# Reordered first gates and output products in one attention, and a down projection laid out as [tokens, features]

### What is the reference?

```python
def fox_attention(h, norm_g, w_in, b_f, q_gain, k_gain, w_out):
    xn = rms_norm(h, norm_g)
    q, k, v, f_logit, o_gate = jnp.split(xn @ w_in, [D, 2 * D, 3 * D, 3 * D + H], axis=-1)
    ...                                   # 16 heads of 64; scores with a decay, causal softmax, values
    o = o * jax.nn.sigmoid(o_gate)
    return o @ w_out

def swiglu(u, w_gate, w_up, w_down):      # 1024 -> 2816 -> 1024
    return (jax.nn.silu(u @ w_gate) * (u @ w_up)) @ w_down

def sublayer(h, i, fn, resid_w):
    u = rms_norm_2(h, norm_pre[l, i]) * (1.0 + scale) + shift
    return h + resid_w * gate * rms_norm_2(fn(u), norm_post[l, i])

h = sublayer(h, 2, lambda u: swiglu(u, ffn2_w_gate[l], ffn2_w_up[l], ffn2_w_down[l]), 0.5)   # the end
```

### Which lines change?

In the attention, the first half of the gates' first unit and the first value turn go ahead of the first scores, and the other turns and the gates' second half are put in another order, with other banks. In the last pair, 33 of the products of `fox_out`'s first unit go between the pair's steps, 3 more ahead of the last values, and the rest of that unit right behind them; `gemm("fox_out", ..., resume=True)` begins with the second unit. The last down projection has the hidden activations as stationary operand (128 tokens) and the weights as moving operand (512 features), in eleven units of two tiles of hidden features; four banks collect [tokens, features]. The transposes of the residual and a spread of the gains over the partitions go between its units; the norm's sum is taken by ScalarE along the row, and the store goes out in four parts.

```diff
-TURN_BANK = (6, 7, 2, 6, 2, 7)
+TURN_BANK = (2, 6, 7, 2, 2, 2)
...
-        ("glu2_down", UNIT_MAX, [plain(rows("ffn2_w_down_2"), 0, KD, P)]),
+        ("glu2_down", UNIT, [plain(rows("ffn2_w_down_2"), 0, 12, 0)]),
...  sync
+            for u in range(KF // 2):
+                sp.wait_ge(lo_ready, down + u + 1)
+                sp.dma_start(raw[u % 2][:, 0:UNIT].rearrange("p (k m) -> p k m", m=D), down_w[:, 2 * u:2 * u + 2, :]).then_inc(raw_landed[u % 2], 16)
+            for n in range(4):
+                half = slice(n % 2 * 512, (n % 2 + 1) * 512)
+                sp.wait_ge(out_ready, n + 1)
+                sp.dma_start(out[n // 2 * P:(n // 2 + 1) * P, half], y_tok[:, n // 2, half]).then_inc(out_stored, 16)
...  scalar
+            values_half(0)
             row_exps(0)
             tail_exps(0)
-            values_half(0)
             values_half(2)
...
+            for u in range(2, KF // 2):
+                split_hi((down + u) // 2, u % 2, UNIT)
+                if u == 2:
+                    row_copy(0, 1)
+                    row_copy(1, 3)
+                if u == 4:
+                    row_copy(2, 5)
+            for n in range(4):
+                act.wait_ge(out_done, n + 1)
+                nc.scalar.activation(y_tok[:, n // 2, n % 2 * 512:(n % 2 + 1) * 512], ps[:, n, :], ACT.Square, accum_out=y_sums[:, n:n + 1]).then_inc(out_summed, 1)
+                if n % 2:
+                    t = n // 2
+                    act.wait_ge(y_added, t + 1)
+                    steps.done(nc.scalar.activation(y_rstd[:, t:t + 1], y_sums[:, 2 * t:2 * t + 1], ACT.Ln, bias=eps_col, scale=1.0 / D))
+                    steps.wait()
+                    nc.scalar.activation(y_rstd[:, t:t + 1], y_rstd[:, t:t + 1], ACT.Exp, scale=-0.5).then_inc(norm_rstd, 1)
...  vector
+            gate_out(0)
             row_maxes(0)
             tail_maxes(0)
             values_half(1)
+            values_half(3)
             inverse_diagonals(0)
             tail_diagonal(0)
-            gate_out(0)
-            values_half(3)
-            values_half(5)
...
-            post(9, 9)
+            for n in range(4):
+                t, half = n // 2, slice(n % 2 * 512, (n % 2 + 1) * 512)
+                dve.wait_ge(out_summed, n + 1)
+                if n % 2:
+                    V.tensor_tensor(y_sums[:, 2 * t:2 * t + 1], y_sums[:, 2 * t:2 * t + 1], y_sums[:, n:n + 1], ALU.add).then_inc(y_added, 1)
+                steps.done(V.tensor_tensor(y_tok[:, t, half], ps[:, n, :], gain_rows[:, half], ALU.mult))
+                if n % 2:
+                    steps.wait()
+                    dve.wait_ge(norm_rstd, 10 + t)
+                    for half in (slice(0, 512), slice(512, 1024)):
+                        V.scalar_tensor_tensor(out=y_tok[:, t, half], in0=y_tok[:, t, half], scalar=y_rstd[:, t:t + 1], in1=h_tok[:, t, half],
+                                               op0=ALU.mult, op1=ALU.add).then_inc(out_ready, 1)
...  tensor
+            def first_out(m, kts):
+                hi, lo = (w[0][:, 0:UNIT].rearrange("p (k m) -> p k m", m=UNIT_W) for w in (w_hi, w_lo))
+                for kt in kts:
+                    pe.wait_ge(fox_xl, kt + 1)
+                    for i, (w, x) in enumerate(((hi, kt), (hi, KD + kt), (lo, kt))):
+                        ins = T_.matmul(ps[:, m, 0:L], w[:, kt, m * P:(m + 1) * P], proj1_r[:, x, :], start=(kt == 0 and i == 0), stop=(kt == KD - 1 and i == 2))
+                return ins
+
+            gates_half(0)
+            turn_half(0)
             scores_of(0)
             tail_scores_of(0)
-            turn_half(0)
             turn_half(1)
             turn_half(2)
-            gates_half(0)
             pe.wait_ge(v_by_act, 1)
             turn_half(3)
+            gates_half(1)
+            pe.wait_ge(v_by_dve, 2)
+            turn_half(4)
             pe.wait_ge(v_by_act, 2)
-            turn_half(4)
-            pe.wait_ge(v_by_dve, 1)
-            turn_half(5)
-            gates_half(1)
-            pe.wait_ge(v_by_dve, 3)
             turn_probs(0)
             turn_tail(0)
             for j in range(1, PAIRS):
                 scores_of(j)
...
                 if j + 1 < PAIRS:
                     gates_half(j + 1)
+                else:
+                    pe.wait_ge(lo_ready, OUT + 3)
+                    pe.wait_ge(gate_taken, 4)
+                    first_out(0, range(5))
                 values_of(j - 1)
+                if j + 1 == PAIRS:
+                    evacuated(pe, GATES + 3)
+                    first_out(1, range(6))
                 turn_probs(j)
                 if j % 2 == 0:
                     turn_tail(j // 2)
+            first_out(0, range(5, 6))
             values_of(PAIRS - 1)
+            for kts in (range(6, 7), range(7, KD)):
+                for m in range(2):
+                    ins = first_out(m, kts)
+            ins.then_inc(unit_done, 1)
...
+            def down_products(u, kt, t, n):
+                hi, lo = (w[u % 2][:, 0:UNIT].rearrange("p (k m) -> p k m", m=D) for w in (w_hi, w_lo))
+                k, half, tokens = 2 * u + kt, slice(n * 512, (n + 1) * 512), slice(t * P, (t + 1) * P)
+                for i, (g, w) in enumerate(((g_hi, hi), (g_hi, lo), (g_lo, hi))):
+                    ins = T_.matmul(ps[:, 2 * t + n, :], g[:, k, tokens], w[:, kt, half], start=(k == 0 and i == 0), stop=(k == KF - 1 and i == 2))
+                return ins
+
+            for s in range(2):
+                pe.wait_ge(banks_free[s], down // 2 + 1)
+            for u in range(KF // 2 - 1):
+                pe.wait_ge(lo_ready, down + u + 3)
+                for kt in range(2):
+                    pe.wait_ge(g_lo_ready, 11 * 3 + u + 1)
+                    for t in range(2):
+                        for n in range(2):
+                            ins = down_products(u, kt, t, n)
+                ins.then_inc(unit_done, 1)
+                if u == 0:
+                    pe.wait_ge(mod_read, 6)
+                    for t in range(2):
+                        for n in range(2):
+                            turn_rows(t, n)          # four transposes of h2 each
+                if u == 2:
+                    pe.wait_ge(mod_set, 7)
+                    pe.wait_ge(out_by_act, 2)
+                    spread_gains(0)                  # four products of mod_g with the identity each
+                    pe.wait_ge(out_by_dve, 2)
+                    spread_gains(1)
+            u = KF // 2 - 1
+            pe.wait_ge(lo_ready, down + u + 3)
+            for t in range(2):
+                for n in range(2):
+                    for kt in range(2):
+                        ins = down_products(u, kt, t, n)
+                    ins.then_inc(out_done, 1)
```

More of the change, by code:

```diff
@@ L169, in build_program @@
     ADA_CHAIN = 6
-    SQ_ADDED = {"ffn1_down": 0, "glu1_down": KD, "mix_out": 2 * KD, "glu2_down": 2 * KD + 2}
-    TILE_SQ = {"ffn1_down": 0, "glu1_down": KD, "mix_out": 2 * KD, "glu2_down": 2 * KD + KD // 2}
+    SQ_ADDED = {"ffn1_down": 0, "glu1_down": KD, "mix_out": 2 * KD}
+    TILE_SQ = {"ffn1_down": 0, "glu1_down": KD, "mix_out": 2 * KD}
     ctx = ExitStack()
@@ L299, in build_program @@
         ada_acc, ada_sum = (region(proj_mem, 32 * L + 2 * P * i, 2 * P) for i in range(2))
-        y_tok = region(scratch, 0, 2, D)
         def small_cols(at, n):
             return small[:, at:at + n]
+        y_tok = region(proj_mem, 2304, 2, D)
+        h_tok = region(proj_mem, 4480, 2, D)
+        gain_rows = region(proj_mem, 6656, D)
+        y_sums, y_rstd = small_cols(160, 4), small_cols(164, 2)
         eps_col, one_col, b_f = small_cols(0, 1), small_cols(1, 1), small_cols(2, 1)
@@ L377, in build_program @@
                              "da_ln", "da_rstd_ready", "da_scaled", "da_xh", "da_xl"))
-        out_turned, out_first, out_second = sem("out_turned"), sem("out_first"), sem("out_second")
+        out_turned, out_by_act, out_by_dve, out_done, out_summed, out_ready, y_added = (
+            sem(n) for n in ("out_turned", "out_by_act", "out_by_dve", "out_done", "out_summed", "out_ready", "y_added"))
         merge_hi, merge_lo = sem("merge_hi"), sem("merge_lo")
@@ L408, in stream @@
                         load_pair(GEMMS[name], seg, it)
-            for name in order:
+            for name in order[:-1]:
                 stream(name)
[L412 to L417, removed]
+            down_w, down = rows("ffn2_w_down_2"), GEMMS["glu2_down"]["first"]
+            for u in range(KF // 2):
[5 more added lines that the diff above has]
+                sp.dma_start(out[n // 2 * P:(n // 2 + 1) * P, half], y_tok[:, n // 2, half]).then_inc(out_stored, 16)
+            sp.wait_ge(out_stored, 64)
         @block.scalar
@@ L837, in glu2 @@
                 act.preload_act_table_set(LN_EXP)
-                gemm("glu2_down", tile_squares(1))
             first_half_hi("glu1_up")
@@ L997, in _, with row_copy @@
             glu2()
[L998 to L1001, removed]
```

(87 more changed lines are left out.)

### Where does the old version spend its time?

How to read it: one execution, slowest core, us unless ns; L and a number is a source line. 1 busy time by engine, 2 the same in 40 slices (tenths; PEclk the granted TensorE clock), 3 DMA queues, 4 the chain that set the end, 5 groups by cost and what they waited for, 6 DMA issues and landing times.

```text
span 1452.6 us, 29201 instructions
## 1 busy us (share of the span) xinstructions
PE 1368.9 (94%) x11670; PEld 1322.3 (91%) x11670; DVE 986.3 (68%) x1346; ACT 618.9 (43%) x663; POOL 76.2 (5%) x107
## 2 busy tenths in 40 slices
PE   7989989999999898999998999997999988899997
PEld 5988789999999887999998999997998878899997
DVE  5764558888567764888866777776784346786654
ACT  4263435444344244544433444434334453544432
POOL 3000000000001000000000011100120000000000
PEclk9999989999999999999999999999999999999998
DMA  6641145566856323555677688984673234475671
GB/s 199 205 143 59 59 148 172 173 195 190 225 171 203 118 89 117 176 192 182 195 202 210 203 260 263 285 232 145 217 242 115 88 117 145 148 233 188 197 186 61
DMA packets 263418, 252.34 MB, mean 174 GB/s; under 512 B 4713, under 2 KB 250732, under 8 KB 263348
## 3 DMA queue, kind: packets, MB, share of 16 engines
q1 hardware_dynamic: 252080, 211.96, 48.0%
q0 software_dynamic: 11072, 39.33, 8.1%
q10 hardware_dynamic: 196, 0.06, 0.0%
HBM read 250.28 MB, written 1.05 MB: 173 GB/s over the span
## 4 chain that ended last, share of the span: by engine, by line
PE 79%; DVE 9%; ACT 7%; issue 4%; DMA 1%; DVEq 0%; ACTq 0%; SPq 0%
PE ps L2037 67%; ACT w_hi L435 3%; DVE w_lo L1017 3%; PE ps L2061 2%; PE ps L2246 1%; PE ps L2257 1%; DVE proj L1037 1%; PE ps L2535 1%; DMA raw<-in_ffn_w_down 1%; PE ps L2113 1%; PE ps L2005 1%; ACT scratch L630 1%; PE ps L2181 1%; PE ps L2493 0%; PE ps L2208 0%
## 5 line engine op out<-in xcount | busy, mean ns | idle before, releaser
L2037 PE MATMUL ps<-x_hi,w_hi 128*128 128x272 f32 (+2 forms) x2080 | 600.8, 289 | 11.2 <-DVE w_lo L1017 4.2
L2037 PE MATMUL ps<-x_hi,w_lo 128*128 128x272 f32 (+2 forms) x2080 | 593.0, 285 | 2.2 <-issue 2.2
L2037 PE MATMUL ps<-x_lo,w_hi 128*128 128x272 f32 (+2 forms) x2080 | 592.7, 285 | 0.0
L1017 DVE TENSOR_TENSOR w_lo<-raw,w_hi 128x2048 fp32r<-128x2048 f32 (+1 forms) x184 | 448.8, 2439 | 177.6 <-ACT w_hi L435 176.5
L435 ACT ACTIVATE w_hi<-raw 128x2048 fp32r<-128x2048 f32 (+1 forms) x184 | 372.5, 2025 | 389.8 <-PE ps L2037 370.7
L2037 PEld LDWEIGHTS ps<-x_hi,w_hi 128*128 128x128 f32 x2080 | 393.8, 189 | 14.8 <-issue 12.3
L2037 PEld LDWEIGHTS ps<-x_hi,w_lo 128*128 128x128 f32 x2080 | 394.1, 189 | 2.4 <-issue 2.4
L2037 PEld LDWEIGHTS ps<-x_lo,w_hi 128*128 128x128 f32 x2080 | 394.0, 189 | 0.3
L2037 PE MATMUL ps<-g_hi,w_hi 128*128 128x256 f32 (+2 forms) x768 | 219.1, 285 | 9.6 <-DVE w_lo L1017 3.0
L2037 PE MATMUL ps<-g_hi,w_lo 128*128 128x256 f32 (+2 forms) x768 | 217.8, 284 | 0.0
L2037 PE MATMUL ps<-g_lo,w_hi 128*128 128x256 f32 (+2 forms) x768 | 217.1, 283 | 0.0
(11 more groups left out here) (350 smaller groups left out, 1323.4 us busy)
## 6 DMA issues: line engine op xcount, KB each, us to landing
raw<-in_ffn_w_gate SPq DMA_DIRECT2D x44, 1024.0 KB, 5.3
raw<-in_ffn_w_up SPq DMA_DIRECT2D x44, 1024.0 KB, 5.4
raw<-in_ffn_w_down SPq DMA_DIRECT2D x32, 1408.0 KB, 7.1
v_tok<-in_w_ada POOLq DMA_DIRECT2D x72, 512.0 KB, 4.6
raw<-in_w_in SPq DMA_DIRECT2D x20, 1024.0 KB, 5.1
raw<-in_fox_w_in SPq DMA_DIRECT2D x16, 1024.0 KB, 5.8
raw<-in_hgrn_w_in SPq DMA_DIRECT2D x16, 1024.0 KB, 5.6
raw<-in_fox_w_out SPq DMA_DIRECT2D x4, 1024.0 KB, 5.0
```

The costliest lines, as they stand in the source:

```text
L1017: V.tensor_tensor(w_lo[s][:, 0:size], raw[s][:, 0:size], w_hi[s][:, 0:size].bitcast(F32), ALU.subtract).then_inc(lo_ready, 1)
L2037: ins = T_.matmul(dst, w[:, kt, m * P:(m + 1) * P], x[:, kt, 0:T], start=(kt == 0 and i == 0), stop=(kt == kts - 1 and i == 2))
```

### What were the times without the change?

| | |
|---|---|
| time, median of 3 runs | 1458.62 us (1454.58 to 1458.77) |
| profiled execution, its own time | 1454.24 us |
| its span | 1452.6 us |
| granted TensorE clock, mean | 0.98 |
| PE (TensorE) busy | 1368.9 us, 94% |
| DVE (VectorE) busy | 986.3 us, 68% |
| ACT (ScalarE) busy | 618.9 us, 43% |
| DMA over the span | 252.34 MB, mean 174 GB/s |

### Faster or slower?

New time over old: 0.9867, so faster.

The changed kernel takes 1436.94 us (median of 4 runs, 1435.99 to 1439.83) against 1457.03 us before (median of 4, 1454.58 to 1458.77): a ratio of 0.9867, 95% interval 0.9843 to 0.9890. It is 1.3% faster, about 20 us. The profiled execution took 1439.83 us with a span of 1438.0 us; it is the slowest of its four runs and the one before was the fastest of its own, so the two spans differ by 14.6 us only.

A forecast was written before the change was run, and what follows sets the result against it. TensorE was taken to bound the kernel wherever it is fed, with time lying in its unfed places and the serial end; gains of 6.5, 6.5 and 2.8 us summed to about 16 us, giving 1441.5 us, between 1435 and 1449.

The forecast's parts named there:

- First scores: First attention scores: first gates and value turn fill 3.5 us of idle TensorE, kept clock saves 3 us; about 6.5 us.
- Last pair of heads: Last attention pair: 36 output products fill gaps; 4 us idle and 3 us slow clock, less 0.7 us; about 6.5 us.
- Down projection in its new layout: Last down projection: products unchanged at 62.5 us, 3.2 us turns and spreads, 1 us bank wait, shorter end; net gain 2.8 us.
- The end behind the last product: After the last down projection's last product: square, root chain, two vector passes and store take about 6.9 us, not 13.9.
- The rival that would have turned the sign: Last down projection: 512-column products take 0.32 us, not 0.237; 22 us more, about 1464 us; chance of slower 0.02.

### Why was the prediction right?

The measured 1436.94 us lie inside the range of 1435 to 1449 us, and the kernel became faster, as forecast; the likeliest value, 1441.5 us, was 4.6 us too high. The terms of the sum are 6.5, 6.5 and 2.8 us, 15.8 together, which off the 1458.62 us known then gives 1442.8; the forecast stood 1.3 us lower, and the measured gain is 20 us. The main cause of the outcome is that TensorE stands still 3.6 and 3.8 us less at two places of the first attention, that its clock no longer falls behind them (0.53 and 0.60 before, 1.00 now), and that the serial end behind the last product is 5.4 us long instead of 13.9. The two attention parts brought 0.53% each when made alone, about 7.7 us each, and the down projection 0.28%, about 4 us (0.10 to 0.47%, within which lie the 5.4 us of its trace).

First scores, where the first gates go ahead of them into idle time, predicted 6.5 us: 6.8 us in the trace, from the end of the head sums to the second pair's scores. The 4.2 us in which TensorE waited for VectorE's last norm became 0.6 us, and the clock stayed at 1.00 where it had been 0.53 from 110 to 117 us. The clock's share was measured by itself: with 28 unused products in that gap and nothing moved, the interval shortened by 2.9 us. The prediction had put 3 us down to it. Of the other 3.9 us, 3.5 are idle time used by the 24 gate products (3.0 us) and one value turn, as counted. The last 0.4 us are no gain: another value turn of four products has moved behind the second pair's scores, out of the interval. It costs little there, as the pairs between take only 0.1 us more.

Last pair of heads, where output products go between its steps, predicted 6.5 us: 7.3 us, from its scores to the end of the output projection. TensorE's waits there (1.69, 2.30 and 0.90 us) were 4.9 us and are 1.05 us: 0.52 us ahead of the last values and 0.53 for the last tile's rounding, the new wait that the prediction put at 0.7. The transposes of the probabilities went from 2.95 to 1.35 us. Here the clock was worth more than the 3 us that the prediction gave it: 37 unused products in the gaps alone brought 3.8 us, since the slow clock had also reached into the first products of the output projection (192 of them took 25.9 us, and 24.4 with the unused ones ahead), which the prediction does not name. The other 3.5 us, against the 3.3 predicted (4 less 0.7), are useful work in the idle time. The unused products at both places together made the kernel 0.46% faster with 65 products more (0.25 to 0.67%), about a third of the whole gain.

Down projection in its new layout, with the end behind it, predicted 2.8 us: 5.4 us. This is the term that was mis-sized most. Of its parts, the sixteen transposes of the residual and eight spreads of the gains, priced at 3.2 us, took 3.5: each transpose 0.11 us instead of 0.13, each spread 0.22, which the trace records as two products. The wait for both pairs of banks, predicted at 1 us, was 0.9 us long (TensorE starts 0.1 us after VectorE has read the last of them, at 1367.47 us); but 0.3 us of waiting stood there before, so that it added 0.6. The products were forecast at an unchanged 62.5 us and took 61.5; of that 1.0 us, 0.7 is what the changed kernel lost when each was split into two of 256 columns, 2.7 ns for each product more. The Trainium skill (TensorE: Matmul & The Clock Gate, "Wait — 56ns, not 53.3ns?") states a fixed cost of about 2.5 ns per product at full clock; the difference of the two traces agrees. The same section gives 215.7 ns from start to start for a product of 512 columns at full clock; here it was 233 ns, and the measurement decides. The end behind the last product was forecast at 6.9 us and took 5.4. With the 13.9 us of before the terms close: 3.5 and 0.6 more, 1.0 and 8.5 less, are 5.4 us less. The changed kernel's timeline after the last product:

```profile
1433.39 0.68 DVE L1970 TENSOR_TENSOR proj<-ps,proj 128x512 f32<-128x512 f32 x1
1433.51 0.29 ACT L1025 ACTIVATE small<-small 128x1 f32<-128x1 f32 x1 [0.23 <-DVE small L1969]
1433.84 0.20 ACT L1027 ACTIVATE small<-small 128x1 f32<-128x1 f32 x1
```

L1970 is VectorE's multiplication by the gains, L1025 and L1027 are ScalarE's root chain. The chain is done at 1434.04 us, 0.03 us before the multiplication, so it costs nothing beside it. The last vector pass ends at 1435.55 us. The last 256 KB, one part of four, are stored by 1438.0 us, 2.5 us later, where the prediction took over the 3.3 us of the store of before, which went in two parts of 512 KB.

What the prediction did not have: the clock after gaps that the change leaves alone. Ahead of the first feed-forward part TensorE waits 2.0 us for the rounding of its input, in every kernel. Before the change the clock stayed at 1.00 after it; in the profiled execution of the changed kernel it fell. The first stretch is the kernel before, the two that follow are the changed kernel:

```profile
219.00:221.00 2.00, 1.31 (x10) 1.34 (x11) 2.00 (x6) 2.00 (x7) 0.00 (x0) 1.00 0.85 299
```

```profile
206.00:208.00 2.00, 1.61 (x7) 1.64 (x8) 2.00 (x6) 2.00 (x6) 0.00 (x0) 0.56 0.61 212
208.00:210.00 2.00, 2.00 (x12) 2.00 (x11) 1.12 (x3) 2.00 (x2) 0.00 (x0) 0.58 0.00 0
```

The 72 products behind the gap took 10.78 us instead of 9.45, 1.3 more. It happened again with the last pair's output products alone (10.76), and not in the changed kernel with split down products (9.45), whose instructions are the same up to that point:

```profile
206.00:208.00 2.00, 1.98 (x15) 1.98 (x16) 2.00 (x6) 2.00 (x5) 0.00 (x0) 1.00 0.39 136
208.00:210.00 2.00, 2.00 (x17) 1.98 (x17) 1.11 (x2) 2.00 (x3) 0.00 (x0) 1.00 0.00 0
```

So it comes and goes with the execution. Whether the change makes it more frequent is not shown: the clock fell here in two of the three profiled kernels with output products in the last pair, and in none of the four without. The Trainium skill (TensorE: Matmul & The Clock Gate, "What's actually happening") says that the gate's watch runs freely, whenever the kernel starts, so that the moment of a switch varies. The two executions fit that, the same gap ending at 0.56 in one and at 1.00 in the other; no run here shows it to be the reason. Between there and the last down projection the profiled execution of the changed kernel took 2.7 us more than that of the kernel before. Of these, 1.3 us are the same effect ahead of the second feed-forward part (10.36 us for 72 products instead of 9.05), which also appeared with the unused products alone (10.33); the cause of the other 1.4 us stays open. This is how the two profiled spans come to differ by 14.6 us where the medians differ by 20. The stage gains add up: 6.8, 7.3 and 5.4 are 19.5 us, less 1.3 and 2.7, less 0.7 us of a later start and 0.1 between the pairs, are 14.7 us, against the 14.6 of the spans.

The rival that would have turned the sign, products of 512 columns at 0.32 us and 22 us more for the down projection, did not come about: they took 0.233 us.

### What carries over to other kernels?

Idle time of TensorE between dependent steps can cost twice: the wait itself, and then a stretch at half clock, here 2.9 and 3.8 us behind idle time of 4.2 and 4.9 us. Read both off the stretches before costing a move, and look for independent products that can stand in the gap; before moving anything, unused products in the gap tell what the clock alone is worth. Before a product count is divided into a time, check that the chain holds all the products: a chain may leave the engine before its last instruction.

### What did the runs show of the hardware?

A gap of 2.0 us ahead of the same products left the clock at 1.00 in five of the seven profiled executions and dropped it in two, to 0.56 in the changed kernel, at 1.3 us each. Gaps like this one may be behind the spread between executions of one kernel (29 of the kernel before lay between 1452.65 and 1462.38 us); that is not shown. Unused products in the gaps, with nothing moved, kept the clock at 1.00 and made the kernel 6.4 us faster. Of the 1.0 us that the 264 longer products saved in the down projection, 0.7 us follow from their number, 2.7 ns each; whether the other 0.3 us come from the swapped roles of weights and activations or from the difference between single executions stays open.
